# Cross attention's scores and weighted sums as three rounded products each

## The diff under test

Queries, keys, values and probabilities are split into a rounded part and a rest. ScalarE writes the rounded part (`round_features`, and the read-outs of values and of probabilities, now in the rounded type), VectorE writes the rest (`rest_features`, `rest_value`, `rest_probs`). Each product of scores and weighted sums becomes `three_terms`. The scores stand one step later in q1 and in v0, VectorE's split of v1 moves behind the second softmax, and a granule's low half now waits for the rests of the granule two before it.

```diff
--- before.py
+++ after.py
@@ -1993,7 +1993,7 @@
         return pair((M2.index(name) + 1) % 2)
 
 
-    READ_BY_VECTOR = ["v0", "v1", "oa0", "oa1", "os0", "os1"] + FEATURE_GRANULES
+    READ_BY_VECTOR = ["v0", "v1", "oa0", "oa1", "os0", "os1"] + FEATURE_GRANULES + ["v0x", "v1x"]
     READ_BY_SCALAR = [n for n in M2 if n not in READ_BY_VECTOR + ["mix0", "mix1"]]
 
     def await_read(eng, name):
...
@@ -2778,17 +2778,23 @@
     mem_row = cell("mem_row", 13, [P, MEM])
     mem_diag = cell("mem_diag", 14, [P, NT, P])
     mem = cell("mem", 19, [P, NT, D])
-    key_feat = cell("key_feat", 2, [P, KD, T])
-    value = cell("value", 4, [P, NT, D])
-    query_feat = cell("query_feat", 6, [P, KD, T])
+    key_hi = cell("key_hi", 2, [P, KD, T], F32R)
+    key_lo = cell("key_lo", 17, [P, KD, T], F32R)
+    value_hi = cell("value_hi", 4, [P, NT, D], F32R)
+    value_lo = cell("value_lo", 21, [P, NT, D], F32R)
+    query_hi = cell("query_hi", 6, [P, KD, T], F32R)
+    query_lo = cell("query_lo", 19, [P, KD, T], F32R)
     probs = cell("probs", 13, [P, 2, NT, 512])
-    probs_T = cell("probs_T", 15, [P, 2, 4, T])
+    probs_hi = cell("probs_hi", 15, [P, 2, 4, T], F32R)
+    probs_lo = [cell(f"probs_lo{hp}", n, [P, 4, T], F32R) for hp, n in enumerate((8, 0))]
     attn_both = cell("attn_both", 17, [P, KD, 2, T], F32R)
     attnT_hi, attnT_lo = attn_both[:, :, 0, :], attn_both[:, :, 1, :]
     xs_small = cell("xs_small", 23, [P, 8, 16])
     row_max, minus_max, row_sum, inv_sum = (xs_small[:, j, :] for j in range(4))
     q_scale = xs_small[:, 4, 0:NT]
     SCALE = XDH ** -0.5
+
+    XA_ROUNDED = {("probs", 0): 8, ("value", 0): 10, ("probs", 1): 12, ("attn", 0): 14, ("value", 1): 16, ("attn", 1): 18}
 
     def xa_tensor(pe):
         def run(unit, name, xhi, xlo, at, waits=(None, None)):
...
@@ -2831,19 +2837,22 @@
                 mm = pe.matmul(work[:, 3, t * P:(t + 1) * P], ones[:, :], mem_diag[:, t, :], start=True, stop=True)
             mm.then_inc(S["mem_row_done"], 1)
 
+        def three_terms(pe, to, held_hi, held_lo, moved_hi, moved_lo, first, last):
+            pe.matmul(to, held_hi, moved_hi, start=first, stop=False)
+            pe.matmul(to, held_hi, moved_lo, start=False, stop=False)
+            return pe.matmul(to, held_lo, moved_hi, start=False, stop=last)
+
         def scores(hp):
             def go():
-                pe.wait_ge(S["query_feat_ready"], 2 * (hp + 1))
-                pe.wait_ge(S["key_feat_ready"], 2 * (hp + 1))
+                pe.wait_ge(S["features_split"], 6 + 2 * hp)
                 if hp:
                     pe.wait_ge(S["probs_ready"], 4)
                 for t in range(NT):
                     for h in range(2):
                         for k in range(2):
-                            kt = 4 * hp + 2 * h + k
-                            mm = pe.matmul(work[:, 2 + t, h * MEM:(h + 1) * MEM],
-                                           query_feat[:, kt, t * P:(t + 1) * P], key_feat[:, kt, :],
-                                           start=k == 0, stop=k == 1)
+                            kt, tok = 4 * hp + 2 * h + k, slice(t * P, (t + 1) * P)
+                            mm = three_terms(pe, work[:, 2 + t, h * MEM:(h + 1) * MEM], query_hi[:, kt, tok],
+                                             query_lo[:, kt, tok], key_hi[:, kt, :], key_lo[:, kt, :], k == 0, k == 1)
                 mm.then_inc(S["scores2"], 1)
             return go
 
...
@@ -2864,8 +2873,9 @@
                     for blk in range(2):
                         c = slice((2 * hp + h) * XDH + blk * P, (2 * hp + h) * XDH + (blk + 1) * P)
                         for m in range(NT):
-                            mm = pe.matmul(work[:, 2 + h, blk * T:(blk + 1) * T], value[:, m, c],
-                                           probs_T[:, hp, 2 * h + m, :], start=m == 0, stop=m == NT - 1)
+                            mm = three_terms(pe, work[:, 2 + h, blk * T:(blk + 1) * T], value_hi[:, m, c],
+                                             value_lo[:, m, c], probs_hi[:, hp, 2 * h + m, :],
+                                             probs_lo[hp][:, 2 * h + m, :], m == 0, m == NT - 1)
                 mm.then_inc(S["weighted"], 1)
             return go
 
...
@@ -2880,8 +2890,8 @@
         run_features("k0", memT, {(0, 4): mem_rows, (0, 7): x_features(0), (1, 3): x_features(1)})
         run_features("k1", memT, {})
         run_features("q0", xT, {})
-        run_features("q1", xT, {(0, 3): scores(0)})
-        run("v0", "v0x", memT_hi, memT_lo, {(0, 1): scores(1), (0, 3): probs_features(0), (1, 3): probs_features(1)})
+        run_features("q1", xT, {(0, 4): scores(0)})
+        run("v0", "v0x", memT_hi, memT_lo, {(0, 2): scores(1), (0, 3): probs_features(0), (1, 3): probs_features(1)})
         run("v1", "v1x", memT_hi, memT_lo, {(0, 2): weighted(0)})
         a, b = units["xa.o_a"], units["xa.o_b"]
         pe.wait_ge(S["attn_split"], 2)
...
@@ -2901,13 +2911,20 @@
             wait_unit_done(act, units["xa." + unit])
             for t in range(NT):
                 act.activation(dst[:, t, :], m2_banks(name)[t], ACT.Copy,
-                               scale=scale[:, t:t + 1]).then_inc(S["act_read"], 1)
+                               scale=scale[:, t:t + 1]).then_inc(S["xa_rounded"], 1)
+
+        def round_features(unit, i):
+            g = FEATURE_GRANULES.index(unit + "ab"[i])
+            q, k = (M2.index(unit + "ab"[i]) + 1) % 2, slice(4 * int(unit[1]) + 2 * i, 4 * int(unit[1]) + 2 * i + 2)
+            act.wait_ge(S["features_made"], g + 1)
+            act.activation((query_hi if unit[0] == "q" else key_hi)[:, k, :],
+                           proj[:, q, 0, :].rearrange("p (b t) -> p b t", b=2), ACT.Copy).then_inc(S["xa_rounded"], 1)
 
         def low_part(unit, i):
             wait(act, gran_done, units["xa." + unit].g + i + 1)
             g = FEATURE_GRANULES.index(unit + "ab"[i])
-            if 2 <= g < 6:
-                act.wait_ge(S["key_feat_ready"], g - 1)
+            if g >= 2:
+                act.wait_ge(S["features_split"], g - 1)
             q = (M2.index(unit + "ab"[i]) + 1) % 2
             act.activation(proj[:, q, 0, :].rearrange("p (b t) -> p b t", b=2), acc[:, 2 * q:2 * q + 2, T:2 * T],
                            ACT.Copy).then_inc(S["low_parts"], 1)
...
@@ -2942,35 +2959,43 @@
         round_xt(act, B_XA, 0)
         low_part("k0", 0)
         split("k1", 1)
+        round_features("k0", 0)
         round_xt(act, B_XA, 1)
         low_part("k0", 1)
         split("q0", 0)
+        round_features("k0", 1)
         low_part("k1", 0)
         split("q0", 1)
+        round_features("k1", 0)
         low_part("k1", 1)
         split("q1", 0)
+        round_features("k1", 1)
         low_part("q0", 0)
         split("q1", 1)
+        round_features("q0", 0)
         low_part("q0", 1)
+        round_features("q0", 1)
         split("v0", 0)
         softmax(0)
         low_part("q1", 0)
         normalise(0)
+        round_features("q1", 0)
         split("v0", 1)
         low_part("q1", 1)
+        round_features("q1", 1)
         split("v1", 0)
+        features("probs_t", 1, probs_hi[:, 0, :, :], 0, "xa_rounded")
         softmax(1)
-        features("probs_t", 1, probs_T[:, 0, :, :], 0, "probs_T_ready")
         normalise(1)
         split("v1", 1)
 
-        evac("v0", "v0x", value[:, :, 0:HALF], mem_r)
-        features("probs_t", 2, probs_T[:, 1, :, :], 0, "probs_T_ready")
+        evac("v0", "v0x", value_hi[:, :, 0:HALF], mem_r)
+        features("probs_t", 2, probs_hi[:, 1, :, :], 0, "xa_rounded")
         split("o_a", 0)
         split("o_a", 1)
         attn_round(act, 0)
 
-        evac("v1", "v1x", value[:, :, HALF:D], mem_r)
+        evac("v1", "v1x", value_hi[:, :, HALF:D], mem_r)
         split("o_b", 0)
         attn_round(act, 1)
         split("o_b", 1)
...
@@ -3026,17 +3051,37 @@
             dve.wait_ge(S["low_parts"], g + 1)
             low = proj[:, q, 0, :].rearrange(two, b=2)
             k = slice(4 * int(unit[1]) + 2 * i, 4 * int(unit[1]) + 2 * i + 2)
-            if unit[0] == "q":
-                dlink(dve.tensor_tensor(query_feat[:, k, :], acc[:, 2 * q:2 * q + 2, 0:T], low, ALU.add))
-            else:
-                dlink(dve.tensor_tensor(low, acc[:, 2 * q:2 * q + 2, 0:T], low, ALU.add))
+            dlink(dve.tensor_tensor(low, acc[:, 2 * q:2 * q + 2, 0:T], low, ALU.add))
             dwait(dve)
             dve.sem_inc(S["dve_read"], NT)
             if unit[0] == "q":
-                dve.sem_inc(S["query_feat_ready"], 1)
+                dve.sem_inc(S["features_made"], 1)
             else:
                 row = mem_row[:, :].rearrange("p (b m) -> p b m", b=1).broadcast_to([P, 2, MEM])
-                dve.tensor_tensor(key_feat[:, k, :], low, row, ALU.mult).then_inc(S["key_feat_ready"], 1)
+                dve.tensor_tensor(low, low, row, ALU.mult).then_inc(S["features_made"], 1)
+
+        def rest_features(unit, i):
```

(41 more changed lines are left out.)

## The computation

```python
def memory_cross_attention(u, mem_n, w_q, w_kv, w_o):
    b, s, _ = u.shape
    m = mem_n.shape[1]
    q = (u @ w_q).reshape(b, s, XATTN_HEADS, XATTN_HEAD_DIM)
    k, v = jnp.split(mem_n @ w_kv, 2, axis=-1)
    k = k.reshape(b, m, XATTN_HEADS, XATTN_HEAD_DIM)
    v = v.reshape(b, m, XATTN_HEADS, XATTN_HEAD_DIM)
    scores = jnp.einsum('bshd,bmhd->bhsm', q, k).astype(jnp.float32) * XATTN_SCALE
    probs = jax.nn.softmax(scores, axis=-1).astype(v.dtype)
    o = jnp.einsum('bhsm,bmhd->bshd', probs, v).reshape(b, s, D_MODEL)
    return o @ w_o
```

## Where the time went without the edit

| | us |
|---|---|
| median of three runs (lowest to highest) | 1334.94 (1334.76 to 1335.08) |
| the profiled execution's own time | 1334.76 |
| its span in the trace | 1333.0 |
| TensorE busy | 1324.6 (99%) |
| VectorE busy | 822.4 (62%) |
| ScalarE busy | 789.8 (59%) |
| GpSimd busy | 494.1 (37%) |

### Its profile

One profiled execution on the slowest core, in us unless ns is written; L12 is line 12 of the kernel. 1 busy time (PEld: TensorE's weight loads), 2 busy tenths in 40 slices (PEclk: granted clock), 3 DMA queues, 4 the chain that ended last, 5 costly groups with the idle time before them and its releaser, 6 DMA issues.

```text
span 1333.0 us, 18862 instructions
## 1 busy us (share of the span) xinstructions
PE 1324.6 (99%) x7312; PEld 1119.5 (84%) x7312; DVE 822.4 (62%) x1066; ACT 789.8 (59%) x1083; POOL 494.1 (37%) x204
## 2 busy tenths in 40 slices
PE   9999999999999999999999999999999999999998
PEld 8888888888888888888888877788888888888887
DVE  6657856945556875557856659754335642555776
ACT  7655467456555566555557697577434655655553
POOL 1463023474547104463023321035525524445500
PEclk9999999999999999999999999999999999999999
DMA  9656864234655785555865655355854443655483
GB/s 347 224 188 211 240 240 156 96 121 151 217 187 185 178 303 194 189 189 156 247 234 178 229 179 196 112 178 175 296 175 176 175 172 128 205 186 182 169 228 119
DMA packets 41114, 256.91 MB, mean 193 GB/s; under 512 B 6192, under 2 KB 6736, under 8 KB 12112
## 3 DMA queue, kind: packets, MB, share of 16 engines
q1 hardware_dynamic: 36832, 230.89, 49.6%
q0 software_dynamic: 2304, 16.78, 6.8%
q10 hardware_dynamic: 1904, 8.23, 1.7%
HBM read 254.80 MB, written 1.08 MB: 192 GB/s over the span
## 4 chain that ended last, share of the span: by engine, by line
PE 95%; DVE 2%; ACT 2%; issue 1%; DMA 0%; POOLq 0%; POOL 0%; ACTq 0%; SPq 0%; DVEq 0%
PE acc L376 20%; PE acc L361 14%; PE acc L363 14%; PE acc L362 14%; PE acc L377 12%; PE acc L379 3%; PE acc L2820 2%; PE work L1171 1%; PE acc L2821 1%; PE acc L618 1%; PE acc L619 1%; PE acc L617 1%; PE work L618 1%; PE work L617 1%; PE work L619 1%; PE work L1256 1%
## 5 line engine op out<-in xcount | busy, mean ns | idle before, releaser
L342 POOL TENSOR_TENSOR wlo<-raw,whi 128x2048 fp32r<-128x2048 f32 x80 | 381.9, 4774 | 492.7 <-ACT whi L337 485.1
L337 ACT ACTIVATE whi<-raw 128x2048 fp32r<-128x2048 f32 (+1 forms) x237 | 438.8, 1858 | 100.1 <-PE acc L363 45.6
L342 DVE TENSOR_TENSOR wlo<-raw,whi 128x2048 fp32r<-128x2048 f32 (+1 forms) x157 | 359.7, 2295 | 172.1 <-ACT whi L337 171.7
L376 PE MATMUL acc<-xT,whi 128*128 128x512 f32 x1208 | 428.0, 396 | 0.2
L377 PE MATMUL acc<-xT,wlo 128*128 128x256 f32 x1384 | 373.6, 280 | 0.0
L376 PEld LDWEIGHTS acc<-xT,whi 128*128 128x128 f32 x1208 | 226.5, 188 | 51.8 <-DVE work L839 1.8
L377 PEld LDWEIGHTS acc<-xT,wlo 128*128 128x128 f32 x1384 | 261.2, 189 | 7.0
L361 PE MATMUL acc<-whi,xT 128*128 128x512 f32 x416 | 168.4, 405 | 0.0
L363 PE MATMUL acc<-whi,xT 128*128 128x512 f32 x416 | 162.5, 391 | 0.0
L362 PE MATMUL acc<-wlo,xT 128*128 128x512 f32 x416 | 162.3, 390 | 0.0
L839 DVE TENSOR_TENSOR work<-acc,low_parts 128x512 f32<-128x512 f32 x88 | 61.5, 698 | 84.6 <-ACT low_parts L721 82.6
(11 more groups left out here) (436 smaller groups left out, 1923.1 us busy)
## 6 DMA issues: line engine op xcount, KB each, us to landing
raw<-in_t_ffn_up SPq DMA_DIRECT2D x85, 1024.0 KB, 5.0
raw<-in_t_m_in SPq DMA_DIRECT2D x52, 1024.0 KB, 4.9
raw<-in_t_ffn_down SPq DMA_DIRECT2D x32, 1024.0 KB, 5.5
raw<-in_t_ffn_down POOLq DMA_DIRECT2D x16, 1024.0 KB, 8.4
raw<-in_t_ffn_down SPq DMA_DIRECT2D x16, 512.0 KB, 6.6
raw<-in_t_m_os SPq DMA_DIRECT2D x8, 1024.0 KB, 5.0
raw<-in_t_m_out SPq DMA_DIRECT2D x4, 1024.0 KB, 4.9
sum_rows<-row_scratch ACTq DMA_DIRECT2D x4, 1024.0 KB, 4.6
```

The source lines that it names most:

```text
L337: act.activation(granule(whi, u, i), granule(raw, u, i), ACT.Copy).then_inc(hi_ready, 1)
L342: eng.tensor_tensor(granule(wlo, u, i), granule(raw, u, i), granule(whi, u, i).bitcast(F32), ALU.subtract).then_inc(lo_signal(g)[0], 1)
L376: pe.matmul(to, hi[:, c], both_parts(kt), start=first, stop=False)
```

## Expected

TensorE was taken to bound the stretch, without gaps. About 8.3 us lost to new waits against 2.3 us won made it 6 us slower: 1341.0 us, between 1335.0 and 1344.5, with chance 0.76 for slower.

## On the chip

The kernel now needs 0.6% more time.

The changed kernel takes 1343.35 us (median of four runs, 1341.62 to 1343.64) against 1334.85 before (also of four runs): a ratio of 1.006, 95% interval 1.0047 to 1.0072, so 8.5 us slower. The prediction said 1341.0, between 1335.0 and 1344.5.

The account below looks back on a forecast made before the run.

Parts of the forecast that it names:

- The win: Scores and weighted sums on TensorE: eight float32 products of 3.45 us become 24 of 2.88 in all; four blocks save 2.3 us.
- The chain of collisions: Rest of k0a falls into GpSimd's k1 split, k1a's multiplication into the next, ending near 1065; k1b's join near 1071.5.
- The second scores: Cross attention: the rest of q1b meets GpSimd's split of v0 and holds the second scores by 2 to 2.8 us.
- first scores: Cross attention: the rest of q0a meets GpSimd's split of q1 and holds the first scores by about 1.5 to 2 us.
- late start of the queries' second half: TensorE's q0b, waiting for the join of k1b, starts 4 to 4.7 us late.
- The other side: Subtractions miss GpSimd's splits: 0.7 us lost before q0b, 0.9 before second scores; 1334.2 us, or 1332.7 unwaited; faster: chance 0.10.

## Afterwards

### Why the prediction was right, and where its sum was off

**The cause.** The change made the kernel 8.5 us slower (1334.85 to 1343.35) because VectorE's new subtractions for keys and queries, and one key multiplication that they pushed back, started while GpSimd was subtracting weights, and each then stood still until GpSimd had finished: 0.69 us of work took 4.34, 4.65, 4.68 and 2.80 us, always ending 0.55 or 0.56 us after GpSimd. TensorE, which had no slack there, waited 4.04 us before the second half of the first queries and 2.01 us before the second scores, and after both its granted clock fell to half. The run that shows it: with GpSimd's four subtractions of weights (its splits) cut to 16 of 2048 columns, and every hand-over of the change kept, the kernel took 1333.1 us, 1.7 less than before the change, and TensorE waited 0.5 us in place of 6.

**The win was sized right.** The prediction priced eight float32 products at 3.45 us, 24 rounded ones at 2.88, and four blocks at 2.3 us won. With the weighted sums alone changed, two blocks won 1.0 us (1334.81 to 1333.82, at the edge of what can be told apart), and a block took 2.87 us in the trace. They added no wait.

**The chain of collisions was right.** The prediction let the rest of the first keys fall into GpSimd's split of the next weights, and this push the next key's multiplication into the split after that. It came to pass: the multiplication moved from 1057.77 to 1060.98 us and ended at 1065.63 instead of 1058.46; the low half of the next keys, the rounding of the next weights and VectorE's split queued behind it in ScalarE's and VectorE's fixed order; the join that frees TensorE's banks ran 4.8 us later. It forecast a start of the queries' second half 4 to 4.7 us late; 4.04 us was the wait. With the first of GpSimd's splits cut, and only that, this wait fell to 0.52 us and the kernel to 1338.87 us.

That VectorE waits GpSimd out is what the Trainium skill says in "SBUF — State Buffer", section "SBUF: two separate sides": the pair of ports that the two share is "an **exclusive lock**, not a bandwidth split", held for a whole instruction, and among VectorE's operations it names those with two SBUF inputs. The trace agrees on both sides: 0.69 us became 4.65 with two SBUF operands, while a join, with one operand in an accumulator bank, took 0.69 us in the midst of a split. The Trainium skill also says there that whichever starts first gets the pair. Here all four late operations started after GpSimd, and the other order shows as well: with the splits cut, a GpSimd piece of 16 columns that began 0.11 us into a VectorE multiplication of 0.69 us took 0.66 us, and one that met nothing 0.22.

**The second scores were right, the first were not, and a term was missing.** The prediction gave the first scores 1.5 to 2 us of waiting and the second 2 to 2.8. The second waited 2.01. The first waited for nothing, although the rest ahead of them was held as forecast (4.68 us): after its 4-us wait TensorE ran seven steps of the queries at a granted clock of 0.50, 0.64 us a step instead of 0.35 (the first 0.80), 4.64 us in place of 2.45, and so came to the scores when they were ready. In the profiled execution with only the first of GpSimd's splits cut, the long wait was gone, the clock stayed up, and the first scores did wait, 1.83 us. The clock is the term that the sum lacked. It cost 2.2 us there, which took the place of the forecast wait, and 1.6 us in the second scores, which lasted 4.48 us (1100.45 to 1104.93) instead of 2.88. What the clock added to the kernel is less than these 3.8 us: about 2.0 is an estimate, since 1.83 us would have been waited before the first scores anyway. So the forecast of 1341.0 came as near as it did partly by luck: one omitted loss stood where another that had been forecast did not come.

| | forecast, us | measured, us |
|---|---|---|
| four blocks | -2.3 | -2.3 (4 x 0.57) |
| late start of the queries' second half | +4 to 4.7 | +4.0 |
| first scores | +1.5 to 2 | 0 |
| second scores | +2 to 2.8 | +2.0 |
| half clock after the two waits | none | +3.8 (2.2 and 1.6) |
| sum | +6 | +7.5 |
| the kernel | +6.1 | +8.5 |

In the last column the wait that the clock replaced stands as 0. About 1 us of the measured change is not placed by these rows. 0.5 of it lies ahead of the stretch in the profiled execution (the split at 1042.47 before begins at 1043.00 after), which the changed lines do not reach; other runs of the same stretch were shifted by 0.3 us the other way to 0.6 us this way.

**The other side was named and was real.** The strongest way to a faster kernel was that the subtractions miss GpSimd's splits, with 1334.2 us, or 1332.7 without any wait. With the splits out of the way the kernel took 1333.1 us. The prediction had 0.9 us of waiting before the second scores in that case, and there was none. That kernel leaves out GpSimd work that the kernel before does, so it bounds the other side and does not price it.

### What to carry to other kernels

Before handing VectorE an operation with two SBUF operands, look at what GpSimd does at that time. Here, where GpSimd was subtracting weights, the price was not the operation's own 0.69 us but the rest of GpSimd's instruction on top, up to 4 us. Where engines work fixed lists, one such hold can push the next operation into the next hold, so follow the list until the engine that sets the time wants the result. And price an added wait of the busiest engine with the clock behind it: after two waits of 6.0 us together, work at half the clock lasted 3.8 us longer, about 1.8 of it in place of another wait.

### What the runs showed that was not expected

A wait before the scores did not lower the clock every time. In the whole change the 2.01-us wait was followed by products 0.21 us apart, at a granted clock of 0.50 in the stretch read; in the profiled execution with only the first of GpSimd's splits cut, the waits of 1.83 and 2.15 us were followed by products 0.12 us apart, and the stretches read there were at 1.00. That kernel's seven executions fall in two groups: three, the profiled one among them, took 1337.24 to 1338.03 us at a mean granted clock of 1.000, and four 1338.87 to 1339.24 us at 0.998. Those four have no trace, so where they lost their clock is not shown, nor why the same kernel loses it in some executions and not in others. One of the four executions of the changed kernel took 1341.62 us with a mean granted clock of 0.998, the others 1343.30 to 1343.64 with 0.996: a difference of 1.7 us, about the size of the second loss of clock, though that execution has no trace to show which was missing.

The first collision, with the one that it brings on, held more than half of the loss: cutting a single GpSimd instruction of 5.08 us, on an engine that is busy 37% of the span, gave back 4.5 us of 8.5 (1343.35 to 1338.87).
